# Projection matmuls in a two-tile order: quarter by quarter over a pair of token tiles

### Which function is being tuned?

```python
def hybrid_layer(x, mem, ...):
    pr = split_projection(x @ w_in)          # 1024 -> q, k, v, z of all branches and the gates g
    ...
    o_a = dsa_attention(aq, ak, av, iq, ik, pr['i_w'])       # top-k sparse
    o_b = moba_attention(bq, bk, ...)                        # block sparse
    o_c = rms_norm(diff_attention(cq, ck, cv, lam), diff_norm) * (1.0 - lam_init)
    o_d = mla_attention(qn, qr, kn, kr, dv)
    o_e = memory_attention(...)
    o = jnp.stack([o_a, o_b, o_c, o_d, o_e], axis=2).reshape(b, t, N_BRANCH, BRANCH_W)
    y = o * jax.nn.silu(pr['z'].reshape(b, t, N_BRANCH, BRANCH_W))
    u = jnp.einsum('btnc,ncd->btnd', y, w_branch)
    g = jax.nn.sigmoid(pr['g'].reshape(b, t, N_BRANCH, d))
    out = jnp.sum(g * u, axis=2) @ w_out
    return layer_norm(DN_ALPHA * x + out, ln_g, ln_b)
```

### What was edited?

A new step "mm" holds the projection's matmuls. It takes one block of 128 weight rows (a quarter of a half) for the two tiles of a pair: for each of the three products it issues one matmul for the even tile and one for the odd tile, with the same moving operand and into their two banks. The "grp" steps (evictions, branch products) of both tiles follow after the pair's last quarter, one directly after the other. The waits for the pair's banks and inputs stand before its first quarter. The steps of the attention stay at the same places of the list.

```diff
--- before.py
+++ after.py
@@ -151,6 +151,7 @@
 
 
     groups = [(c, kh, t, part) for c in ORDER for kh in range(2) for t in range(NT) for part in range(2)]
+    assert NT % 2 == 0
     at = {g: i for i, g in enumerate(groups)}
     extra = [[] for _ in groups]
 
@@ -203,7 +204,10 @@
     extra[at[("O1", 1, 3, 1)]] += [("l1", 2), ("l2", 1), ("l1", 3), ("l2", 2), ("l2", 3)]
     steps = list(start)
     for g, more in zip(groups, extra):
-        steps.append(("grp",) + g)
+        c, kh, t, part = g
+        steps.append(("mm",) + g)
+        if t % 2 and part:
+            steps += [("grp", c, kh, t - 1, 1), ("grp", c, kh, t, 1)]
         steps += more
     return steps
 
@@ -615,25 +619,34 @@
                 new_layer([gemm, u_done, s_done, t_done, v_done, m_done], L)
                 for step in PLAN:
                     kind = step[0]
-                    if kind == "grp":
+                    if kind == "mm":
                         _, c, kh, t, part = step
                         w = WIDTH[c]
-                        if kh == 0 and part == 0:
-                            claim(f"G{t}")
-                        if c == ORDER[0] and kh == 0:
-                            pe.wait_ge(rest.sem, rest.at(L, ("x", t, 1)))
-                        if c[0] == "O" and kh == 0:
-                            pe.wait_ge(rest.sem, rest.at(L, ("m", t, 1)))
+                        low, quarter = t - t % 2, 2 * (t % 2) + part
+                        pair = (low, low + 1)
+                        if quarter == 0:
+                            if kh == 0:
+                                for i in pair:
+                                    claim(f"G{i}")
+                            if c == ORDER[0] and kh == 0:
+                                for i in pair:
+                                    pe.wait_ge(rest.sem, rest.at(L, ("x", i, 1)))
+                            if c[0] == "O" and kh == 0:
+                                for i in pair:
+                                    pe.wait_ge(rest.sem, rest.at(L, ("m", i, 1)))
                         if t == 0 and part == 0:
                             pe.wait_ge(lo_done.sem, lo_done.at(L, (c, kh)))
-                        wh, wl = (half_view(b, w_slot(c, kh), c) for b in (WH, WL))
-                        for k in range(2 * part, 2 * part + 2):
-                            kk = 4 * kh + k
-                            last = product3(G[t][:, 0:w], XTH[:, kk, t * P:(t + 1) * P], XTL[:, kk, t * P:(t + 1) * P],
-                                            wh[:, k, :], wl[:, k, :], kk == 0, kk == KD - 1)
-                        if part == 0:
-                            continue
-                        last.then_inc(gemm.sem, gemm.step((c, kh, t)))
+                        wh, wl = (half_view(b, w_slot(c, kh), c)[:, quarter, :] for b in (WH, WL))
+                        kk = 4 * kh + quarter
+                        for left, right in ((XTH, wh), (XTH, wl), (XTL, wh)):
+                            for i in pair:
+                                last = nc.tensor.matmul(G[i][:, 0:w], left[:, kk, i * P:(i + 1) * P], right,
+                                                        start=kk == 0 and left is XTH and right is wh,
+                                                        stop=kk == KD - 1 and left is XTL)
+                                if quarter == 3 and left is XTL:
+                                    last.then_inc(gemm.sem, gemm.step((c, kh, i)))
+                    elif kind == "grp":
+                        _, c, kh, t, part = step
                         if kh == 1:
                             if c in ("A0", "B0", "C0", "IX"):
                                 freed[f"G{t}"] = (copied, L, (c, t))
```

### Where does the old version spend its time?

One profiled execution on the slowest core, in us unless ns is written; L12 is line 12 of the kernel. 1 busy time (PEld: TensorE's weight loads), 2 busy tenths in 40 slices (PEclk: granted clock), 3 DMA queues, 4 the chain that ended last, 5 costly groups with the idle time before them and its releaser, 6 DMA issues.

```text
span 1487.8 us, 18187 instructions
## 1 busy us (share of the span) xinstructions
PE 1438.9 (97%) x6944; PEld 1129.4 (76%) x6944; DVE 643.7 (43%) x1577; ACT 597.2 (40%) x1244; POOL 476.2 (32%) x211
## 2 busy tenths in 40 slices
PE   5899999999999999999999999999999999999995
PEld 4876877777877678888888678777787767788884
DVE  5556644323226433324276664542322544333245
ACT  3454434334245354432245443443333443544222
POOL 3322342223322233333353134323223232333423
PEclk9999999999999999999999999999999999999998
DMA  5311121222212213232322112211212221220411
GB/s 217 114 57 58 59 90 51 72 79 65 73 51 71 71 47 113 72 99 85 118 58 84 57 57 85 85 57 51 100 57 60 72 72 61 78 93 29 142 57 57
DMA packets 67126, 114.32 MB, mean 77 GB/s; under 512 B 2784, under 2 KB 26720, under 8 KB 67040
## 3 DMA queue, kind: packets, MB, share of 16 engines
q1 hardware_dynamic: 67040, 113.16, 23.1%
HBM read 111.05 MB, written 2.10 MB: 76 GB/s over the span
## 4 chain that ended last, share of the span: by engine, by line
PE 90%; DVE 6%; DMA 2%; ACT 1%; issue 1%; SPq 0%; POOL 0%; ACTq 0%; DVEq 0%
PE product L600 21%; PE product L602 19%; PE product L601 19%; PE scores L800 9%; PE context L828 5%; PE transposed L813 3%; PE branch_product L600 2%; PE branch_product L602 2%; PE branch_product L601 2%; PE transposed L743 1%; DMA raw_weights<-in_w_in_dram 1%; DMA values_and_gates<-in_ln_b_dram 1%; DVE index_scores L1145 1%; PE scores L762 1%; DVE norm_stats L1073 1%; DVE residual L1079 1%
## 5 line engine op out<-in xcount | busy, mean ns | idle before, releaser
L578 POOL TENSOR_TENSOR weights_rest<-raw_weights,weights_head 128x1024 fp32r<-128x1024 f32 (+3 forms) x176 | 406.1, 2313 | 945.4 <-ACT weights_head L851 945.3
L600 PE MATMUL product<-weights_head,stationary_head 128*128 128x512 f32 (+3 forms) x1408 | 583.5, 414 | 0.1
L602 PE MATMUL product<-weights_head,stationary_rest 128*128 128x512 f32 (+3 forms) x1408 | 537.8, 382 | 0.0
L601 PE MATMUL product<-weights_rest,stationary_head 128*128 128x512 f32 (+3 forms) x1408 | 537.5, 382 | 0.0
L600 PEld LDWEIGHTS product<-weights_head,stationary_head 128*128 128x128 f32 x1408 | 267.1, 190 | 94.7 <-issue 54.0
L602 PEld LDWEIGHTS product<-weights_head,stationary_rest 128*128 128x128 f32 x1408 | 266.1, 189 | 52.2
L601 PEld LDWEIGHTS product<-weights_rest,stationary_head 128*128 128x128 f32 x1408 | 267.6, 190 | 40.4 <-issue 3.8
L851 ACT ACTIVATE weights_head<-raw_weights 128x1024 fp32r<-128x1024 f32 (+3 forms) x176 | 176.3, 1009 | 97.7 <-PE product L602 63.5
L963 ACT ACTIVATE probabilities<-probabilities,negated_maxima 128x256 f32<-128x256 f32 (+3 forms) x160 | 88.4, 552 | 257.1 <-DVE negated_maxima L1179 256.8
L1179 DVE CUSTOM_DVE_ANT_0 probabilities<-scores,consts_sb 128x256 f32<-128x256 f32 (+3 forms) x136 | 62.5, 460 | 159.3 <-PE scores L800 159.2
L800 PE MATMUL scores<-queries_keys_T 64*128 64x128 f32 (+11 forms) x320 | 125.2, 471 | 0.0
(11 more groups left out here) (154 smaller groups left out, 1355.0 us busy)
## 6 DMA issues: line engine op xcount, KB each, us to landing
raw_weights<-in_w_in_dram SPq DMA_DIRECT2D x52, 1024.0 KB, 5.1
raw_weights<-in_w_in_dram SPq DMA_DIRECT2D x36, 512.0 KB, 4.7
raw_weights<-in_w_branch_dram SPq DMA_DIRECT2D x20, 512.0 KB, 3.6
raw_weights<-in_w_out_dram SPq DMA_DIRECT2D x8, 1024.0 KB, 5.6
merged<-in_w_mem_kv_dram SPq DMA_DIRECT2D x4, 1024.0 KB, 10.1
raw_weights<-in_w_in_dram SPq DMA_DIRECT2D x4, 832.0 KB, 4.5
raw_weights<-in_w_in_dram SPq DMA_DIRECT2D x4, 592.0 KB, 9.8
residual<-in_x_dram SPq DMA_DIRECT2D x4, 512.0 KB, 11.8
```

Of the source, the lines that this page charges most:

```text
L578: nc.gpsimd.tensor_tensor(WL[:, sw, half], RAW[:, sr, half], WH[:, sw, half].bitcast(F32), ALU.subtract).then_inc(lo_done.sem, lo_done.ste ...
L600: nc.tensor.matmul(dst, xh, wh, start=start, stop=False)
L601: nc.tensor.matmul(dst, xh, wl, start=False, stop=False)
L602: return nc.tensor.matmul(dst, xl, wh, start=False, stop=stop)
```

### How long did it take before?

| what | value |
|---|---|
| time, median of 3 runs | 1487.14 us (1485.12 to 1487.86) |
| the profiled execution: its span in the trace (its own time is not listed apart; the three times are 1487.86, 1487.14 and 1485.12 us) | 1487.8 us |
| TensorE matmuls, busy | 1438.9 us (97% of the span), 6944 instructions |
| TensorE weight loads (beside the matmuls) | 1129.4 us (76%), 6944 instructions |
| VectorE, ScalarE, GpSimd, busy | 643.7, 597.2, 476.2 us (43%, 40%, 32%) |
| the chain of work that ended last | TensorE 90%, VectorE 6%, DMA 2% |
| granted clock of TensorE in 40 slices | 9 tenths or more in all but the last (8) |
| idle TensorE time before the branch product's first matmuls (line 600) | 3.3 us in all |

### What did the forecast say?

The prediction took TensorE to bound the kernel almost everywhere (busy 97% of the span). It added 70 us for waits on bank U and 10 us for joint waits and the end, giving 1,567 us, range 1,543 to 1,592.

### What happened to the run time?

Run time went up by 7.6%.

The changed kernel took 1601.05 us (median of 4 runs, 1598.43 to 1603.72), against 1486.88 us before: a ratio of 1.0764, 95% interval 1.0747 to 1.0781. It is 114 us slower; forecast were 1,567 us in a range of 1,543 to 1,592.

What follows compares the result with a forecast made beforehand.

Steps and rivals of the forecast that it cites:

- No gain from alternating banks or sharing the moving operand: In the projection's matmuls on TensorE: next to nothing expected from changing banks or from neighbours sharing the moving operand.
- The price of one wait: Second branch product waiting for bank U in gate chunks: 32 pairs x 1.95 + 8 of E x 1.0 = 70 us.
- The clock, put at nothing: TensorE's granted clock during the new waits: the prediction gave no term for a fall to a lower level.
- The other joint waits: Waits for x, merged tiles and freed D0 banks half a pair earlier, plus two last tiles ending together: 10 us.
- The way in which the kernel could have become faster: Projection matmul spacing falls to 0.213 us, at most 59 us gained; new waits cost 40 us: 1,468 us; faster 4%.

### Why the direction was right and the size too small

**The main cause.** The kernel became 114 us slower mainly because the two tiles of a pair now end together, and their branch products, which share one PSUM bank, follow each other directly. TensorE, which the kernel waits for nearly everywhere, stands still until VectorE has used the first one. Two runs show it from both sides: with the alternating matmuls kept and the branch products twelve matmuls apart again, the time fell from 1601.05 to 1513.67 us; with the old matmul order and only the joint end added, it rose from 1487.8 to 1573.40 us. So 86 to 87 of the 114 us belong to it.

**No gain from alternating banks or sharing the moving operand: right.** The argument was that a matmul after a change of bank started 0.23 us later in the old trace, as all others did. With the change, 24 matmuls that alternate took 0.227 us each. Nor did the order cost anything between the projection's matmuls: with the branch products apart and the inputs waited for one tile at a time, the trace has 873.8 us from one of them to the next in 3780 spacings, against 876.2 us in 3784 before.

**The price of one wait: right.** It was summed from VectorE's two instructions and the signal, less the normal spacing: about 1.95 us for a pair of branches A to D, 1.0 us for branch E, 70 us for 40 pairs. Measured were 74.2 us. Most pairs lose 1.74 us (1.97 less 0.23); four lose 3.7, since VectorE's addition takes 2.68 us instead of 0.69 while GpSimd subtracts weights. The mean of 0.93 us that went into the sum covered both kinds: in the kernel before, ten of the 64 additions took 1.78 to 2.80 us. The 0.1 us for the signal stood on no row; in the changed kernel TensorE started 0.06 us after VectorE's end (331.85 to 331.91). With the bank released after VectorE's first instruction, the 40 pairs lost 41.9 us and the kernel took 1553.72 us, so it is the time until the release that counts.

**The step that failed: two terms of the sum were too small.** The forecast added 70 us for the wait for the bank, 10 us for all other new waits and nothing for TensorE's clock, 80 us in all. Of the 34 us that were missing, about 4 are the bank's waits (74), about 13 what came on top of them, which agrees with the clock, and about 16 the other waits (26 instead of 10).

**The clock, put at nothing.** The waits were taken at their own length. But in the gate chunks, eight of the nine spacings of 2.27 us or more had a stretch at a granted clock of about 0.5 (1.2 GHz) that began within 1.5 us of their end, and none of the 31 shorter ones had. Up to the last matmul, time at the lower level grew from 20 to 51 us, all of it in the gate chunks, which costs at most 15 us more (an estimate: half of the growth). With the bank released early, no spacing was over 1.61 us, and the gate chunks had no time at the lower level. In the run with the joint end alone, the time rose by 85.6 us while the 40 waits add up to 75.1; its 21 us more at the lower level are worth at most 10 of the difference.

**The other joint waits: mis-sized.** The text gave 10 us to everything else, from the 2 to 3 us that a tile's matmuls no longer cover. Running the first chunk and the first output chunk tile by tile again took off 8.5 us, so the wait for both tiles' inputs alone is nearly that whole term. With the branch products apart and these inputs mended the kernel still took 1505.14 us, 17.3 us above the one before. In the two traces, aligned by the projection's matmuls, this is spread over steps of at most 2.3 us, among them the index scores, the wait for the banks before chunk D0 and the last gate chunk. TensorE's waits grew by 14.1 us in these traces (33.5 to 47.6), some of them in steps of the attention that did not wait before. That their inputs come later because both tiles of a pair are now evicted at its end is likely, but no run isolated it, and this part stays open.

**The sum.** 114 us are about 87 for the joint end in the gate chunks (74 of waiting, the rest probably the lower clock), 8.5 for the inputs and 17 to 18 that were not taken apart. The way in which the kernel could have become faster, a spacing of 0.213 us with half the waits, did not come about in either part.

### What carries over to other kernels?

Before work on several tiles is interleaved, look at what each tile does at its end: what used to end in turn now ends together, and a single buffer behind it, here one PSUM bank between TensorE and VectorE, turns into a wait for every pair. Interleave the accumulations if you like, but keep the consumers apart in the plan, or let the buffer go as soon as its last reader has read it: here the bank was released only after an addition that no longer read it. A wait on the engine that bounds the kernel costs more than its length if the clock falls behind it, so add that to the price where the trace shows such falls after idle stretches.

### What did the runs show of the hardware that was not expected?

- Changing the PSUM bank with every matmul, and giving two neighbours the same moving operand, leaves the spacing of 512-column float32r matmuls at 0.227 us.
- Waits of a few microseconds in an otherwise busy TensorE were enough to bring the lower clock: in the changed kernel, after 3.95 us between two matmuls (712.60 to 716.55), the granted clock was 0.51 from 717.5 to 720.9 us, though TensorE was busy again by then. After the spacings of 1.24 to 1.97 us it stayed at the higher level. Not every long one brought a fall: one of 2.41 us in the changed kernel and one of 3.69 us in the run with the joint end alone did not.
- VectorE's addition of two SBUF operands of 128x512 took 0.69 us alone and 2.68 us beside a GpSimd subtraction that had begun 0.22 us earlier.
